# Eight-core decoder block: modulation weights first, four shared projection banks, head 0 prepared early, attention memory rearranged

### What does this kernel compute?

```python
h = rms_norm(x, norm1_g) * (1 + scale1) + shift1          # shift1, scale1, ... = silu(c) @ ada_w + ada_b
q, k, v, p, g_attn, g_pool = split(h @ w_in)              # 8 heads x 64
q, k = rms_norm(heads(q), q_norm_g), rms_norm(heads(k), k_norm_g)
# attention: a query sees its own block of 256 tokens and the 3 past blocks
# with the highest q . mean(k of the block), with a relative bias
attn = moba_attention(q, k, v, rel_bias)
pool = (multiscale_pool(p) @ pool_w) * pool_scale
merged = sigmoid(g_attn) * (attn @ w_branch_attn) + sigmoid(g_pool) * (pool @ w_branch_pool)
x = x + gate1 * (merged @ w_out)
h2 = rms_norm(x, norm2_g) * (1 + scale2) + shift2
u_g, u_v = split(causal_dwconv(h2 @ w_up))
x = x + gate2 * ((silu(u_g) * u_v) @ w_down)
```

### What does the change do?

The modulation weights come first, with the bias row ahead of them, and the casting loads of the key, value and query weights wait for certain of their pieces. Keys, values, queries, pooled inputs and gates share banks 1, 2, 3 and 5 in turn, transposes take banks 4 and 6 in turn, and the key sums are DVE reductions of the stored K. The k gain is folded into the q gain. K and V go to DRAM every two tiles instead of four. Two blocks are projected earlier, head 0's K, Q and V are loaded in parts during the last tiles, and its first eight query tiles get their block selection there. V goes from DRAM straight to its place, in 128-byte pieces, without the copy by POOL. Attention tiles and those of the later stages lie elsewhere in the arena. The core of the diff:

```diff
-        Vst = [T0([8, 4 * 64], BF16, 'Vst') for _ in range(2)]
+        Vst = [T0([8, 2 * 64], BF16, 'Vst') for _ in range(4)]
...
-        Kst = [T0([4, 512], BF16, 'Kst') for _ in range(2)]
+        Kst = [T0([4, 256], BF16, 'Kst') for _ in range(4)]
...
         CDMA(cT, cT_d, ['cT'])
-        CDMA(Wkv[:, :, 0:512], win_v[:, :, 512:1024], [('Wkv', 0)], cast=True)
-        CDMA(Wkv[:, :, 512:1024], win_v[:, :, 1024:1536], [('Wkv', 1)], cast=True)
+        CDMA(adabr[0:1], adab_d[:, 0:2048], ['adabr'])
         for kt in range(8):
             DMA('sync', adaw[kt % 4], adaw_v[kt, :, 0:2048], (), [adak[kt % 4]], 'adaw%d' % (kt % 4))
...
+                for c in range(4):
+                    MM(bank(c), onesm[0:1, :], adabr[0:1, c * 512:(c + 1) * 512], True, False, ['onesm', 'adabr'], [('ps', c)])
             for c in range(4):
-                MM(bank(c), cbc[:, kt, :], adaw[kt % 4][:, c * 512:(c + 1) * 512], kt == 0, False,
+                MM(bank(c), cbc[:, kt, :], adaw[kt % 4][:, c * 512:(c + 1) * 512], False, kt == 7,
                    [adak[kt % 4], 'cbc'], [('ps', c)])
+            if kt == 4:
+                CDMA(Wkv[:, :, 0:512], win_v[:, :, 512:1024], [('Wkv', 0)], cast=True, reads=[adak[kt % 4]])
+            if kt == 6:
+                CDMA(Wkv[:, :, 512:1024], win_v[:, :, 1024:1536], [('Wkv', 1)], cast=True, reads=[adak[kt % 4]])
...
-        for pc in range(2):
-            CDMA(adabr[0:1], adab_d[:, pc * 1024:(pc + 1) * 1024], ['adabr'])
-            for c in range(2):
-                MM(bank(2 * pc + c), onesm[0:1, :], adabr[0:1, c * 512:(c + 1) * 512], False, True, ['onesm', 'adabr'], [('ps', 2 * pc + c)])
-        P.op('scalar', lambda e: e.mul(gk256, gkcol, 1.0 / 256.0), ['gkcol'], ['gk256'])
         P.op('scalar', lambda e: e.mul(gqcol, gqcol, 0.125), ['gqcol'], ['gqcol'])
+        TT('vector', gqcol, gqcol, gkcol, ALU.mult, ['gqcol', 'gkcol'], ['gqcol'])
         CP('scalar', shift1rep, psum[:, 0:1024], [('ps', 0), ('ps', 1)], ['shift1'])
         STT(G1rep, psum[:, 1024:2048], 1.0, g1r, ALU.add, ALU.mult, [('ps', 2), ('ps', 3), 'g1r'], ['G1rep'])
-        CDMA(Wqp[:, :, 0:512], win_v[:, :, 0:512], [('Wqp', 0)], cast=True)
-        CDMA(Wqp[:, :, 512:1024], win_v[:, :, 1536:2048], [('Wqp', 1)], cast=True)
+        CDMA(Wqp[:, :, 0:512], win_v[:, :, 0:512], [('Wqp', 0)], cast=True, reads=['G1rep'])
+        CDMA(Wqp[:, :, 512:1024], win_v[:, :, 1536:2048], [('Wqp', 1)], cast=True, reads=['G1rep'])
...
-        ZK = [1, 2, 5]
         zrr = [0, 0]
 
         def zbank():
             zrr[0] += 1
-            return ZK[zrr[0] % 3]
-
-        def gbank():
+            return (1, 2, 3, 5)[zrr[0] % 4]
+
+        def tbank():
             zrr[1] += 1
-            return (1, 2, 5, 3)[zrr[1] % 4]
+            return (4, 6)[zrr[1] % 2]
...
+                zv = zbank()
                 for k in range(8):
-                    MM(bank(3), hv[:, k, :], Wkv[:, k, 512:1024], k == 0, k == 7, [hk, ('Wkv', 1)], [('ps', 3)])
+                    MM(bank(zv), hv[:, k, :], Wkv[:, k, 512:1024], k == 0, k == 7, [hk, ('Wkv', 1)], [('ps', zv)])
                 headnorm(zk, knp[s], ('knp', s), pos % 4, s)
-                gv, tlv = (wt // 4) % 2, wt % 4
-                CP('vector', Vst[gv].rearrange("p h (t d) -> p h t d", d=64)[:, :, tlv, :],
-                   bank(3).rearrange("p (h d) -> p h d", d=64), [('ps', 3)], [('Vst', gv)])
-                if tlv == 3:
-                    t0 = wt - 3
-                    DMA('sync', VS_v[:, :, t0 * 64:(t0 + 4) * 64], Vst[gv], [('Vst', gv)], [('VS', wt // 4)], 'vst%d' % gv)
+                bb, u = wt // 2, wt % 2
+                vs = bpos[bb] % 4
+                CP('vector', Vst[vs][:, :, u * 64:(u + 1) * 64], bank(zv).rearrange("p (h d) -> p h d", d=64), [('ps', zv)], [('Vst', 2 * vs + u)])
+                if u == 1:
+                    DMA('sync', VS_v[:, :, bb * 128:(bb + 1) * 128], Vst[vs], [('Vst', 2 * vs), ('Vst', 2 * vs + 1)], [('VS', bb)], 'vst%d' % vs)
...
+                tb = tbank()
                 for hp in range(4):
-                    TR(bank16(4)[:, hp * 128:(hp + 1) * 128], knp[s][:, hp * 128:(hp + 1) * 128], ident_bf,
-                       [('knp', s), 'ident_bf'], [('ps', 4)])
+                    TR(bank16(tb)[:, hp * 128:(hp + 1) * 128], knp[s][:, hp * 128:(hp + 1) * 128], ident_bf,
+                       [('knp', s), 'ident_bf'], [('ps', tb)])
+                bb, u = wt // 2, wt % 2
+                ks = bpos[bb] % 4
+                CP('scalar', Kst[ks][:, :, u * 128:(u + 1) * 128], bank16(tb, 512).rearrange("p (h t) -> p h t", t=128),
+                   [('ps', tb)], [('Kst', 2 * ks + u)])
+                if u == 1:
+                    kk = [('Kst', 2 * ks), ('Kst', 2 * ks + 1)]
+                    DMA('sync', KS_v[:, :, bb * 256:(bb + 1) * 256], Kst[ks], kk, [('KS', bb)], 'kst%d' % ks)
+                    P.op('vector', lambda e: e.tensor_reduce(out=kms[:, :, bb], in_=Kst[ks], axis=AX.X, op=ALU.add),
+                         kk, [('kms', bb)], dur=1.25)
+            if own(wt) or wt >= 64:
+                tb = tbank()
                 for hp in range(4):
-                    MM(psum[:, 6 * 512 + hp * 64 + wt: 6 * 512 + hp * 64 + wt + 1], knp[s][:, hp * 128:(hp + 1) * 128],
-                       onesb[:, 0:1], True, True, [('knp', s), 'onesb'], [('ps', 6)])
-                gk_, tlk = (wt // 4) % 2, wt % 4
-                ACT(Kst[gk_][:, :, tlk * 128:(tlk + 1) * 128],
-                    bank16(4, 512).rearrange("p (h t) -> p h t", t=128), AF.Copy,
-                    [('ps', 4), 'gkcol'], [('Kst', gk_)], scale=gkcol)
-                if tlk == 3:
-                    t0 = wt - 3
-                    DMA('sync', KS_v[:, :, t0 * 128:(t0 + 4) * 128], Kst[gk_], [('Kst', gk_)], [('KS', wt // 4)], 'kst%d' % gk_)
...
+        border = list(range(24)) + [27, 24, 31, 25, 26, 28, 29, 30]
+        bpos = {}
+        for i_, bb_ in enumerate(border):
+            bpos[bb_] = i_
+        order = [2 * bb_ + u_ for bb_ in border for u_ in range(2)]
+        order = order[:16] + [64, 65] + order[16:]
+        TK = Alloc(205, 206)
+        kms = TK([4, 32], F32, 'kms')
+        kmp = TK([4, 32], BF16, 'kmp')
+        kmT4 = kmeanT[0:64].rearrange("p (hp two) b -> p hp two b", two=2)
+
+        def kmean_half(i):
+            bs = slice(16 * i, 16 * i + 16)
+            ACT(kmp[:, :, bs], kms[:, :, bs], AF.Copy, [('kms', 16 * i + j) for j in range(16)], [('kmp', i)], scale=1.0 / 256.0)
+            for two in range(2):
+                DMA('sync', kmT4[:, :, two, bs], kmp[two * 64:two * 64 + 64, :, bs], [('kmp', i)], [('kmeanT', 'ab'[i] + str(two))],
+                    'kmt%d%d' % (i, two))
+
+        T2c = Alloc(184.5, 205)
+        Kaug0 = T2c([8192], BF16, 'KaugA', parts=96)
+        Qaug0 = T2c([QP], BF16, 'QaugA', parts=96)
+        T2 = Alloc(44.5, 104.5)
+        Vaug0 = T2([64, 128], BF16, 'VaugA')
+        Kaug1 = T2([8192], BF16, 'KaugB', parts=96)
+        Vaug1 = T2([64, 128], BF16, 'VaugB')
+        ada2 = [T2([1024], F32, 'ada2') for _ in range(2)]
+        aacc = T2([1024], F32, 'aacc')
...
+        Tnear = [T2b([640], F32, 'Tnear') for _ in range(2)]
...
+        attnT = T2b([4, QT], BF16, 'attnT')
+        Qaug1 = T2b([QP], BF16, 'QaugB', parts=96)
...
+        def p2_k(h, j):
+            b = h % 2
+            DMA('sync', Kaug[b][0:64, j * 2048:(j + 1) * 2048], KS[h, :, j * 2048:(j + 1) * 2048],
+                [('KS', 8 * j + i) for i in range(8)], [KA(b, j)], 'ka%d%d' % (b, j))
+
+        def p2_v(h, j):
+            b = h % 2
+            DMA('sync', Vaug[b][:, j * 16:(j + 1) * 16, 64 * b:64 * b + 64],
+                VS[h, :, j * 1024:(j + 1) * 1024].rearrange("p (t d) -> p t d", d=64),
+                [('VS', 8 * j + i) for i in range(8)], [VA(b, j)], 'va%d%d' % (b, j))
+
+        def p2_q(h, j):
+            b = h % 2
+            c0, c1 = ((0, 1024), (1024, QT))[j]
+            DMA('sync', Qaug[b][0:64, c0:c1], QS[h, :, c0:c1], [('QS', i) for i in (range(4), range(4, 9))[j]],
+                [QA(b, 'q%d' % j)], 'qa%d%d' % (b, j))
+
...
+        def p2_gate(h, t0=0, t1=17, nb=32, early=False):
...
+            done = -1
             if pos >= 1:
                 wt = order[pos - 1]
                 stageC(pos - 1, wt)
-                if wt < 56 and wt % 8 == 7:
+                if own(wt) and wt % 8 == 7:
                     gq += [lambda sl=wt // 8, gt=gt: gates(sl, gt) for gt in range(0, 16, 2)]
                 if wt == 65:
                     gq.append(gates_halo)
-            for _ in range(2):
+                    p2_konst(0)
+                if wt < 64 and wt % 2 == 1:
+                    done = bpos[wt // 2]
+            if done == 15:
+                kmean_half(0)
+                p2_k(0, 0)
+                p2_k(0, 1)
+                p2_q(0, 0)
+            if done == 26:
+                p2_vones(0)
+                p2_v(0, 0)
+                p2_v(0, 1)
+                p2_q(0, 1)
```

(184 more changed lines are left out.)

201 lines of the change are left out of this document (60 added, 141 removed).

### What did one profiled run look like?

How to read it: one execution, slowest core, us unless ns; L and a number is a source line. 1 busy time by engine, 2 the same in 40 slices (tenths; PEclk the granted TensorE clock), 3 DMA queues, 4 the chain that set the end, 5 groups by cost and what they waited for, 6 DMA issues and landing times.

```text
span 2039.6 us, 39913 instructions; the slowest of 8 cores (2021.6 to 2039.6 us)
## 1 busy us (share of the span) xinstructions
PE 1779.2 (87%) x13956; PEld 1204.8 (59%) x13956; DVE 1074.9 (53%) x1441; ACT 1083.3 (53%) x1396; POOL 688.8 (34%) x641
## 2 busy tenths in 40 slices
PE   5578888888888599998999999989884999999999
PEld 2235545445544477776767777764332888888444
DVE  0254534445453455465564644426773888888222
ACT  1244544445543388787878889872222666665000
POOL 1486756666664200011010000005563444443000
PEclk8799989999999799989989999999986999999999
DMA  9943333444334512123040110424547734341332
GB/s 246 173 117 107 93 103 89 119 125 125 93 84 145 149 63 79 54 77 102 30 130 12 48 27 2 84 64 125 157 151 130 94 39 42 33 43 12 104 109 98
DMA packets 151647, 187.50 MB, mean 92 GB/s; under 512 B 57926, under 2 KB 119750, under 8 KB 148700
## 3 DMA queue, kind: packets, MB, share of 16 engines
q1 hardware_dynamic: 92284, 154.92, 25.8%
q0 software_dynamic: 59168, 30.02, 11.9%
HBM read 170.77 MB, written 44.12 MB: 105 GB/s over the span
## 4 chain that ended last, share of the span: by engine, by line
PE 77%; DMA 6%; DVE 5%; ACT 5%; issue 4%; POOL 3%; SPq 0%; DVEq 0%; ACTq 0%; POOLq 0%
PE psum L387 74%; ACT arena L395 4%; PE psum L391 3%; POOL arena L403 2%; DMA arena<-ada_w 2%; DVE arena L403 1%; DVE arena L414 1%; DMA arena<-xw 1%; DMA arena<-wup 1%; DVE psum L403 1%; POOL arena L439 1%; DVE arena L593 1%; DVE arena L421 1%; DMA VS<-arena 1%; DMA arena<-SGS 1%
## 5 line engine op out<-in xcount | busy, mean ns | idle before, releaser
L387 PE MATMUL psum<-arena 128*128 128x256 bf16 (+7 forms) x12828 | 1694.2, 290 | 188.2 <-ACT arena L395 46.5
L387 PEld LDWEIGHTS psum<-arena 128*128 128x128 bf16 (+3 forms) x12828 | 1137.3, 100 | 732.1 <-issue 311.6
L395 ACT ACTIVATE arena<-psum 128x1024 bf16<-128x1024 f32 (+2 forms) x731 | 634.8, 960 | 353.6 <-PE psum L387 292.3
L403 POOL TENSOR_TENSOR arena<-arena 128x1024 bf16<-128x1024 f32 (+3 forms) x211 | 344.6, 1640 | 257.5 <-ACT arena L395 154.2
L414 DVE SCALAR_TENSOR_TENSOR arena<-psum,arena 128x512 f32<-128x512 f32 (+1 forms) x354 | 266.2, 753 | 130.9 <-PE psum L387 110.7
L395 ACT ACTIVATE arena<-psum,arena 128x512 f32<-128x512 f32 (+4 forms) x284 | 206.5, 727 | 180.2 <-PE psum L387 147.0
L403 DVE TENSOR_TENSOR arena<-psum,arena 128x512 f32<-128x512 f32 (+4 forms) x244 | 151.4, 637 | 278.2 <-PE psum L387 164.8
L414 DVE SCALAR_TENSOR_TENSOR arena<-arena 128x1024 f32<-128x1024 f32 (+2 forms) x135 | 216.1, 1610 | 103.7 <-POOL arena L403 69.5
L395 ACT ACTIVATE arena<-arena 128x512 bf16<-128x512 f32 (+3 forms) x173 | 143.7, 831 | 116.4 <-DVE arena L403 60.3
L421 POOL COPY arena<-arena 128x1024 bf16<-128x1024 bf16 x32 | 38.6, 1206 | 476.5 <-PE psum L387 468.4
L439 POOL TENSOR_TENSOR arena<-arena 128x8 f32<-128x8 f32 (+1 forms) x148 | 183.3, 1241 | 18.7 <-POOL arena L437 0.4
(11 more groups left out here) (26 smaller groups left out, 108.1 us busy)
## 6 DMA issues: line engine op xcount, KB each, us to landing
arena<-xw SPq DMA_DIRECT2D x80, 512.0 KB, 4.0
arena<-ada_w SPq DMA_DIRECT2D x32, 512.0 KB, 4.6
arena<-wup POOLq DMA_DIRECT2D x44, 256.0 KB, 5.2
arena<-ada_w SPq DMA_DIRECT2D x8, 1024.0 KB, 18.8
arena<-w_in POOLq DMA_DIRECT2D x8, 1024.0 KB, 41.5
VS<-arena SPq DMA_DIRECT2D x16, 512.0 KB, 3.3
KS<-arena SPq DMA_DIRECT2D x16, 512.0 KB, 3.5
SGS<-arena SPq DMA_DIRECT2D x8, 1024.0 KB, 7.8
```

What stands on the lines that cost most here:

```text
L387: P.op('tensor', lambda e: e.matmul(out, lhsT=lhsT, rhs=rhs, start=start, stop=stop), R, W, dur=d, mode=(rk(lhsT.shape[0]), rk(fs(lhsT)), ...
L395: P.op('scalar', lambda e: e.activation(out=out, in_=in_, func=func, **kw), R, W, dur=edur('scalar', fs(in_)) + (0.1 if 'accum_out' in kw ...
L403: P.op(eng, lambda e: e.tensor_tensor(out=out, in0=in0, in1=in1, op=op), R, W, dur=edur(eng, fs(out)))
```

### How fast was the old version?

| what | value |
|---|---|
| time before, median of 3 (lowest to highest) | 2051.27 us (2046.21 to 2053.26) |
| the profiled execution: its own time, and its span on core 1 | 2041.31 us, 2039.6 us |
| busy over the span: PE, DVE, ACT, POOL | 1779.2, 1074.9, 1083.3, 688.8 us |
| share of PE in the chain that ended last | 77% |
| share of that chain: transfers of wup, of SGS | 1% each |
| 0 to 60 us: PE busy, granted clock, DMA share | 36.24 us, 0.86, 1.00 |
| 60 to 110 us: PE busy, granted clock, DMA share | 25.44 us, 0.67, 0.93 |
| 200 to 400 us: PE, DVE, ACT busy, clock | 167.63, 95.47, 95.44 us, 0.94 |
| 660 to 680 us: PE busy (0.59 and 0.61 us of two tens) | 1.20 us |
| 840 to 1380 us (attention): PE, ACT busy, DMA share | 495.91, 433.58 us, 0.22 |
| the four one-column matmuls of a tile, together | 0.24 us |
| a DVE sum of 128x512 to 128x8 (line 593), mean | 679 ns |
| a store of V: 512 KB in pieces of 512 bytes, to landing | 3.3 us |

### What was predicted before the run?

The prediction took TensorE to bound projections and attention, with 77% of the chain of waits. Start 20, projections 35, head 0 22 and later seams 8 + 8 summed to 93 us, so 1958 us, range 1915 to 2005.

### Faster or slower?

Slower: a run takes 1.9% more time than it did.

The changed kernel takes 2087.83 us (median of 4 runs, 2081.54 to 2096.77) beside 2048.74 us for the kernel before: a ratio of 1.0193, 95% interval 1.0139 to 1.0247. It is slower by about 39 us. Executions that a lower clock on one die or both made over 1.5% longer are left out of every time and ratio here.

A forecast was written before the change was run, and what follows sets the result against it.

The forecast's parts named there:

- 35 us for the projections: Projections: fewer TensorE waits through shared banks, and key sums moved to VectorE, together 35 us.
- The strongest way to slower: Attention: V in 128-byte pieces takes 106 us, seven heads each wait 24 us, about 2126 us; chance of slower 0.04.
- TensorE's waits for the value copy and the transpose bank: Projections: waits of 26.2 and 21.8 us; four shared banks and two transpose banks return about half, 24 us.
- the one-column matmuls: Projections: four per tile cost 0.24 us, over 64 tiles 15 us, replaced by VectorE sums.
- waits that would move elsewhere: Projections: the total was put at 35 us because some of the waits will move elsewhere.
- Start: Kernel start: modulation weights ahead of everything and bias row first bring the first projection about 20 us earlier.
- Head 0 early: Between projections and attention: loading and gating early removes value-store and query-load waits, saving 22 us.
- Later seams: Merge start and up-projection: 8 us from the gate load, 8 us from up-projection weights whose memory comes free earlier.
- the term of 8 us for these weights: Up-projection: its weights are 1% of the chain, 20 us; their memory comes free earlier, 8 us.
- the 8 us for the merge's gate load: Merge start: it stands behind a 4.7 us gate load, with the pooling weights near it; 8 us.

### Why was the prediction wrong?

The forecast was 93 us faster, 1958 us; the kernel became 39 us slower, 2088 against 2049 us. Two steps of the prediction failed. It counted gains at the start, in the projections and at the seams between stages and had no term for attention; attention grew from 659 to 723 us (medians of the eight cores), and 36 to 40 of these 64 us come from one small operation on VectorE. And it counted 35 us for the projections, where the part that was to give them costs time by itself. About 12 of the 39 us are no stage's: they come from cores that ran at a lower clock (last section).

**The missing term, the first step that failed: VectorE waits in order for each head's bias table.** Before, all eight tables lay in memory and were finished once. The change has room for two, so each head loads the next head's table and finishes it on VectorE. The kernel's ordering put that operation directly behind its load, where VectorE stood idle for 15 us over the heads (core 3; up to 3.5 us at a time) while the copy that frees an output bank and the additions to the scores waited behind it. With V staged as before the change, and the operation made to depend on the middle of the head, attention fell from 715 us (720 us in a second such kernel) to 679 us, and the kernel from 1.0087 to 0.9944 of the time before. That is 36 to 40 of the 64 us, and it alone turns the sign once V is staged. It is more than twice the waits themselves. Part of the difference is TensorE's clock: after one such wait it stood at 1.2 GHz for 6.8 us, and over attention TensorE was busy for 635 us at a granted clock of 0.91 in the changed kernel, 606 us at 0.96 before, and 613 us at 0.95 with V staged and the table held, for nearly the same matmuls (core 3).

**The strongest way to slower was named, with the wrong mechanism and size.** The prediction feared that V in 128-byte pieces would land too late and hold up whole heads, for about 170 us. The pieces landed in time, 6.2 us from the start of their issue (median, core 3). What they cost was SyncE's time to issue them, 51.4 us in all against 2.6 us for the contiguous loads (core 3), with the modulation weights queued behind. Direct loads of V alone in the kernel before cost 1.05%, about 20 us, of which 14.5 us in attention; with V staged again, alone, the changed kernel's attention fell from 723 to 715 us.

**Projections: 35 us forecast, the second step that failed.** The sum took half of TensorE's waits for the value copy and the transpose bank as returned, 24 us, and 15 us for the one-column matmuls, less 4 us for waits that would move elsewhere. The shared banks did remove these waits (41 to 3 us), but TensorE met another in their place: it waited 68.6 us for the head normalisation, where with the same key sums and the old banks it waited 16.1 us (core 3). The shared banks and the key sums on VectorE together, put alone into the kernel before, made it 0.9% slower; the sums with the old banks made it 0.4% faster, 7 us where 15 were forecast. A wait that ends last is not worth its length if another ends close behind it. In the changed kernel the banks matter less: with V staged and the table held, putting the old banks back took it from 2030.4 to 2022.6 us. What else holds up its projections stays open.

**Start: 20 us forecast, 18 us measured** by the new start alone (attention began at 671 instead of 689 us). The first projection came 26 us earlier; in the changed kernel's chain of waits 19.7 us for projection weights and 13.8 us for a tile now stand behind the modulation.

**Head 0 early: 22 us forecast.** The seam itself closed: 46 us lay between the last projection and the first score before, none after. But the last projection ended 23 us later (666.6 against 643.2 us), with head 0's tables and selection now among the projections. With all parts in, attention began at 666.4 us, 23 us earlier than before, where start, projections and this seam were to give 77 us. Had the measured 18 us earlier (start) and 18 us later (banks and sums) simply added, early loading would have given about 22 us at this point; by the same sum for the changed kernel with the old banks it gave 2 us (661.9 us measured, 664 us expected), so the parts don't add and its own worth stays open. Head 0 itself became 11 us longer, and 15 us in the kernel with V staged and the table held; the second half of its block selection now lies inside it, but no run isolated that.

**Later seams: 16 us forecast, 14 us measured** up to the first matmul of the up-projection (217.0 to 202.9 us). The wait for the up-projection weights just before it, 12.1 us on core 3, is gone, with 2.7 us of idle time left; so 9 of the 14 us answer the term of 8 us for these weights, and the other 5 the 8 us for the merge's gate load. The channel products kept their time.

With banks, V and table all undone the kernel took 2022.6 us, 0.9904 of before. The 20 us that this is faster (2042.8 us for the kernel before beside it) is what the rest of the change gave, less than a quarter of the forecast; where the projections lost the remainder is open.

### What carries over to other kernels?

A small load that becomes periodic is an operation on an in-order engine as well: place its first use well behind its issue by a dependence, and look at what stands behind it on that engine. Moving an operation in the source does nothing where a scheduler orders by estimated times; look for its place in the trace. And before a listed wait is counted as gain, ask which wait would end next: here a part that removed 38 us of waits brought 52 us of another.

### What did the runs show of the hardware?

Issuing a load of 2048 pieces of 128 bytes kept SyncE for 1.26 us (median, core 3) and up to 4.78 us, where a contiguous load of a whole head's V, four times the data, took 0.33 us.

In the profiled execution of the changed kernel cores 4 and 5 had a granted clock of 0.80 from 200 to 400 us while core 4's TensorE was busy for 180.8 of 200 us. Core 4's clock records of that stretch hold 0.81 of full speed (2.4 GHz) for 150 us, half speed (1.2 GHz) for 22 us and full speed for 28 us. Over the whole run cores 4 and 5 stood at 0.81 for 284 us, cores 6 and 7 for 154 us, and cores 0 to 3 at no time. Core 3 of the same execution, with 170.5 us busy, had 0.93. Core 4:

```profile
200.00:400.00 200.00, 180.78 (x1107) 98.59 (x1106) 103.49 (x106) 87.50 (x149) 126.61 (x120) 0.80 0.34 97
```

Core 3:

```profile
200.00:400.00 200.00, 170.46 (x1219) 100.69 (x1219) 106.08 (x110) 94.41 (x160) 127.16 (x122) 0.93 0.37 103
```

Core 4 did 1107 matmuls in that stretch, core 3 1219. Cores 4 and 5 began attention at 682.1 and 679.2 us, cores 0 to 3 at 657.6 to 662.9 us. In each of the four runs of the changed kernel one or two pairs of cores had a mean clock of 0.90 to 0.92, the other cores 0.92 to 0.94, and the slowest of the others ended at 2064 to 2072 us. So 12 to 28 us of each run's time came with this, and without it the kernel would still be slower than the 2049 us before. No run tells why these cores and not others.
